# Channel-major matmuls regrouped: two of 512 columns, then two of 256, across two output blocks

## The diff under test

Form A gets a function of its own, `alternate`. It lists the pairs of a tile, with the two output blocks in turn where the tile has both, and issues them in groups of two: the two 512-column matmuls, then the two 256-column ones. In the down projection the two pairs of a group are of the same block, and the eleventh stands alone. The other forms are as before. Ring, semaphores and evictions stay as they are.

```diff
--- before.py
+++ after.py
@@ -353,6 +353,26 @@
         def no_evict(c):
             pass
 
+        def alternate(eng, p, pair, s, c, t):
+
+            mats = p.mats(c, t)
+            last = None
+            if len(mats) == 2:
+                order = [(mats[b], q) for q in range(len(mats[0][1])) for b in (0, 1)]
+            else:
+                order = [(mats[0], q) for q in range(len(mats[0][1]))]
+            for g in range(0, len(order), 2):
+                for (b, ks, width, col, first, final), q in order[g:g + 2]:
+                    kt, k = ks[q]
+                    w = slice(kt * width + col, kt * width + col + P)
+                    eng.matmul(G[:, 2 * pair + b, :], hi[:, s, w], p.rhs(k), start=first and q == 0, stop=False)
+                for (b, ks, width, col, first, final), q in order[g:g + 2]:
+                    kt, k = ks[q]
+                    w = slice(kt * width + col, kt * width + col + P)
+                    last = eng.matmul(G[:, 2 * pair + b, 0:TOK], lo[:, s, w], p.rhs(k)[:, 0, :], start=False,
+                                      stop=final and q == len(ks) - 1)
+            return last
+
         def pe_phase(eng, name, between=None, norm=None, halves=None):
 
 
@@ -377,15 +397,13 @@
                     if name.startswith("down") and c == 0 and t < 2:
                         eng.wait_ge(h_lo, HB // 2 * int(name[-1]) + (6 if t == 0 else 11))
                     last = None
-                    for b, ks, width, col, first, final in p.mats(c, t):
+                    if p.form == "A":
+                        last = alternate(eng, p, pair, s, c, t)
+                    for b, ks, width, col, first, final in p.mats(c, t) if p.form != "A" else ():
                         bank = 2 * pair + b
                         for q, (kt, k) in enumerate(ks):
                             st, sp = first and q == 0, final and q == len(ks) - 1
-                            if p.form == "A":
-                                w = slice(kt * width + col, kt * width + col + P)
-                                eng.matmul(G[:, bank, :], hi[:, s, w], xhl(k), start=st, stop=False)
-                                last = eng.matmul(G[:, bank, 0:TOK], lo[:, s, w], xhl(k)[:, 0, :], start=False, stop=sp)
-                            elif p.form == "N":
+                            if p.form == "N":
                                 w = slice(kt * width + col, kt * width + col + P)
                                 out = G[:, 2 * pair + b // 2, b % 2 * TOK:(b % 2 + 1) * TOK]
                                 eng.matmul(out, hi[:, s, w], xhl(k)[:, 0, :], start=st, stop=False)
```

## The computation

```python
def first_block(x, ...):
    h = rmsnorm(x, norm1_gain[l])
    proj = h @ w_in[l]                       # 2048 -> 7176
    ...
    x = x + jnp.concatenate([o_a, o_b], axis=-1) @ w_out[l]
    h = rmsnorm(x, norm2_gain[l])
    x = x + conv_ffn(h, w_ffn_gate[l], w_ffn_up[l], ...)   # 2048 -> 5632, twice, and back
    ...
def second_block(x, mem, ...):
    for i in range(2):
        if i == 1:
            k_blocks, v_blocks, k_mean = moba_shared_kv(h, w_kv_shared)
        u = h @ w_in[i]                      # 2048 -> 4096
        ...
        branch = multiscale_pool(...) if i < 1 else moba_attention(...)
        mem_o = memory_attention(mem_q, mem, w_mem_kv[i])
        y = mixed @ w_out[i]
        h = layer_norm(DEEPNORM_ALPHA * h + y, ln_g[i], ln_b[i])
```

## Baseline

| quantity | value |
|---|---|
| time, median of 3 runs | 2138.14 us (2138.12 to 2150.66) |
| the profiled execution: its own time, its span | 2133.87 us, 2132.1 us |
| granted TensorE clock, mean | 0.982 of full speed |
| TensorE matmul busy | 2046.8 us, 96% |
| TensorE weight load busy | 1783.6 us, 84% |
| VectorE busy, ScalarE busy | 1274.9 us (60%), 880.3 us (41%) |
| chain that ended last: TensorE | 93% |
| of it the 512-column matmuls of form A (line 386) | 48% |
| of it the 256-column matmuls of form A (line 387) | 25% |
| mean DMA rate | 175 GB/s |

### Its profile

One profiled execution on the slowest core, in us unless ns is written; L12 is line 12 of the kernel. 1 busy time (PEld: TensorE's weight loads), 2 busy tenths in 40 slices (PEclk: granted clock), 3 DMA queues, 4 the chain that ended last, 5 costly groups with the idle time before them and its releaser, 6 DMA issues.

```text
span 2132.1 us, 26159 instructions
## 1 busy us (share of the span) xinstructions
PE 2046.8 (96%) x11467; PEld 1783.6 (84%) x11467; DVE 1274.9 (60%) x1120; ACT 880.3 (41%) x779; POOL 32.1 (2%) x54
## 2 busy tenths in 40 slices
PE   7999999999889999999999999899999799999996
PEld 6888898888778888888888888788887688888885
DVE  4566555456576666556666655556866553566655
ACT  5445444443444444334444433333433334334532
POOL 1000000000000000000000000000000200000001
PEclk9999999999989999999999999899999899999998
DMA  8566545535545565676655567456465355654551
GB/s 280 178 217 195 161 139 159 161 124 188 177 158 182 194 197 153 189 211 197 197 194 183 156 188 225 126 160 191 147 194 177 111 186 180 185 149 139 199 196 60
DMA packets 378061, 373.38 MB, mean 175 GB/s; under 512 B 6398, under 2 KB 348219, under 8 KB 376923
## 3 DMA queue, kind: packets, MB, share of 16 engines
q1 hardware_dynamic: 376544, 365.19, 55.3%
q0 software_dynamic: 944, 6.36, 0.8%
q10 hardware_dynamic: 459, 0.16, 0.0%
HBM read 367.49 MB, written 4.19 MB: 174 GB/s over the span
## 4 chain that ended last, share of the span: by engine, by line
PE 93%; DVE 4%; ACT 2%; issue 1%; POOL 1%; DVEq 0%; ACTq 0%; POOLq 0%
PE G L386 48%; PE G L387 25%; PE G L397 4%; PE G L399 4%; PE G L398 4%; PE SB L611 2%; PE TB L509 1%; DVE hl_ring L338 1%; ACT hl_ring L335 1%; PE OB L632 1%; DVE xres L566 0%; DVE ringscr L1540 0%; PE OB L635 0%; PE TB L887 0%; DVE arena L489 0%
## 5 line engine op out<-in xcount | busy, mean ns | idle before, releaser
L386 PE MATMUL G<-ahl,hl_ring 128*128 128x512 f32 x3648 | 1283.4, 396 | 38.1 <-issue 31.9
L338 DVE TENSOR_TENSOR hl_ring<-raw,hl_ring 128x2048 fp32r<-128x2048 f32 (+1 forms) x364 | 786.7, 2164 | 503.8 <-ACT hl_ring L335 502.4
L387 PE MATMUL G<-ahl,hl_ring 128*128 128x256 f32 x3648 | 1021.4, 280 | 0.0
L335 ACT ACTIVATE hl_ring<-raw 128x2048 fp32r<-128x2048 f32 (+1 forms) x364 | 658.9, 1812 | 602.5 <-PE G L387 485.7
L386 PEld LDWEIGHTS G<-ahl,hl_ring 128*128 128x128 f32 x3648 | 686.9, 188 | 196.3 <-issue 40.3
L387 PEld LDWEIGHTS G<-ahl,hl_ring 128*128 128x128 f32 x3648 | 691.4, 190 | 0.4 <-issue 0.2
L386 PE MATMUL G<-hhl,hl_ring 128*128 128x512 f32 x704 | 244.2, 392 | 0.0
L387 PE MATMUL G<-hhl,hl_ring 128*128 128x256 f32 x704 | 196.1, 278 | 0.0
L386 PEld LDWEIGHTS G<-hhl,hl_ring 128*128 128x128 f32 x704 | 131.8, 187 | 29.8
L387 PEld LDWEIGHTS G<-hhl,hl_ring 128*128 128x128 f32 x704 | 132.6, 188 | 0.0
L397 PE MATMUL G<-hl_ring,ahl 128*128 128x512 f32 x256 | 100.2, 392 | 0.0
(11 more groups left out here) (289 smaller groups left out, 1521.9 us busy)
## 6 DMA issues: line engine op xcount, KB each, us to landing
raw<-in_w_in SPq DMA_DIRECT2D x120, 1024.0 KB, 5.5
raw<-in_w_out SPq DMA_DIRECT2D x48, 1024.0 KB, 5.5
raw<-in_w_ffn_gate SPq DMA_DIRECT2D x44, 1024.0 KB, 5.1
raw<-in_w_ffn_up SPq DMA_DIRECT2D x44, 1024.0 KB, 5.2
raw<-in_w_ffn_down SPq DMA_DIRECT2D x64, 704.0 KB, 4.9
raw<-in_w_kv_shared SPq DMA_DIRECT2D x24, 1024.0 KB, 5.2
raw<-in_w_mem_kv SPq DMA_DIRECT2D x16, 1024.0 KB, 7.5
raw<-in_pool_w SPq DMA_DIRECT2D x4, 576.0 KB, 3.9
```

The lines of the kernel that those rows point to most:

```text
L335: eng.activation(hi[:, s, 0:size], raw[:, r, 0:size], ACT.Copy).then_inc(hi_ready, 1)
L338: eng.tensor_tensor(lo[:, s, 0:size], raw[:, r, 0:size], hi[:, s, 0:size].bitcast(F32), ALU.subtract).then_inc(lo_ready, 1)
L386: eng.matmul(G[:, bank, :], hi[:, s, w], xhl(k), start=st, stop=False)
L387: last = eng.matmul(G[:, bank, 0:TOK], lo[:, s, w], xhl(k)[:, 0, :], start=False, stop=sp)
```

## On the chip

The edit hardly moved the run time (-0.45%).

| | before | after |
|---|---|---|
| median of 20 runs each | 2147.83 us | 2136.82 us |
| lowest and highest | 2137.78 to 2151.78 us | 2134.95 to 2138.65 us |
| the profiled execution: its own time, its span | 2133.87 us, 2132.1 us | 2136.57 us, 2134.8 us |

The ratio of the times is 0.9955, 95% interval 0.9944 to 0.9966: the changed kernel is 0.45% faster. Two things in the table do not fit a saving of work. The profiled execution of before was shorter than the profiled one of after, and before's times spread over 14 us, after's over less than 4.

A forecast was written before the change was run, and what follows sets the result against it. TensorE was taken to bound the kernel by start-to-start spacing: 228 + 231 + 120 + 115 = 694 ns a group against 693, some 2 to 3 us on 2138, so 2140 us expected, between 2124 and 2152.

The forecast's parts named there:

- the sum: Channel-major projections: 228 + 231 + 120 + 115 = 694 ns per new four against 693 before, 2 to 3 us of 2138.
- the period of before: Old order in channel-major projections: 346.7 ns a pair, read from twelve pairs in 4.16 us; two pairs 693 ns.
- the new group: Two 512s then two 256s in the channel-major projections: 694 ns, for each of about 2,272 groups of four.
- The two borrowed steps: Successions taken from elsewhere in the kernel: 512 to 512 at 228 ns, 256 to 256 at 120 ns.
- The two ways out: Channel-major groups might differ from 694 ns: some 10 us faster, or 11 ns more each and 2164 us.
- The way to slower: Second 256 loads weights under a 256 alone: 130 ns, not 120; 2164 us. Slower by over 1%: 0.07.
- The way to faster: In the new groups, 256s step at 115 ns and both steps after a 512 at 228; some 10 us faster.
- writing to two PSUM banks in turn: In the channel-major projections, spacing does not move at a bank change, so this should give nothing by itself.

## Review

### Why the prediction was wrong, and what held

**What was measured.** The median fell from 2147.83 to 2136.82 us, ratio 0.9955 (0.9944 to 0.9966). The prediction was 2140 us, no change, with a sum that made the new order 2 to 3 us slower. The time lies inside the range that was given, but the kernel got faster, beyond its interval. That 2140 is so near 2136.82 is luck: the sum stood on 2138.14 us, the median of three runs of before, two of which were low ones; the median of 20 is 2147.83 us.

**The main cause.** Before, the stream of alternating 512- and 256-column matmuls ran at one of two periods, 346.7 or 353.3 ns a pair, at the same granted clock and with waits that differ by 1 us, and kept it until something interrupted it. Two executions of the unchanged kernel show it: in one the MLP's 2,112 pairs took 733.6 us and the whole 2133.87 us, in the other 748.0 us and 2150.32 us. Over 27 later runs of it the times went from 2133.30 to 2153.64 us, with a median of 2144.18. With two 512s and then two 256s there is one period, 348.3 ns, the same run takes 738.1 us, and the times stay within 3.7 us. The gain in the median is the difference between a mixture of 346.7 and 353.3 and a steady 348.3; that the timed runs of before are such mixtures is inferred from the traced ones. Against before at its best nothing is gained: 2134.95 us is the lowest time after, 2133.30 us the lowest before.

**The step that failed: the period of before.** The sum set 694 ns for a new group against 693 ns for two pairs of before. It took the 693 from one stretch in which the run had the short period, and applied it to all 4,608 pairs. The pairs that ran at 353.3 ns, about 840 in the first traced execution and about 3,360 in the slower one, were left out. The numbers were in reach: a stretch in the last layer of the same trace had 13 pairs in 4.59 us, 353 ns each, and the profiled execution, 2133.87 us, was below all three timed runs, 2138.12 to 2150.66 us. These three were the first sign that the kernel has more than one speed, and the prediction did not ask what made them differ.

**The term that was mis-sized: the new group.** The sum had 228 + 231 + 120 + 115 = 694 ns, by rows from the token-major and the pool projection. Measured means in the new stream are 233 from 512 to 512, 233 from 512 to 256, 115 from 256 to 256 and 116 from 256 to 512, 697 ns. Against the short period the new group thus costs 3 to 4 ns more and not 1. The two borrowed steps missed by 5 ns each in opposite directions, which hid the error in the sum. A step depends on more than its two widths; in one trace of before the very same step from 512 to 256 has a mean of 230 to 232 or of 236 to 237 ns, by the period that its run has.

**The two ways out.** The way to slower did not happen: a second 256 whose weights are loaded under a 256 alone was feared at 130 ns; it took 115. The way to faster, some 10 us if the second 256 steps at 115 and both steps behind a 512 at 228, met the 11 us by its number only: the 256 did step at 115, but the steps behind a 512 took 233, and the group came to 697 ns and not to less than 693. Its own terms, 228 + 228 + 115 + 115 = 686 ns, would have made 16 us and not 10.

**What held.** That writing to two PSUM banks in turn gives nothing by itself: with the turn alone and the old order of widths the kernel took 2142.90 us, ratio 1.0008 (0.9986 to 1.0030), with both periods back. The grouping alone, one block after the other, took 2137.94 us, ratio 0.9971 (0.9955 to 0.9988), at 349 ns a pair. The waits hardly moved, as forecast: TensorE waited 31.9 us for issue before and after, and 65.0 and 63.8 us in all.

**What stays open.** Why the alternation has two periods, and why the grouped order has one, was not shown. Weight load, operand reads or write-back into PSUM may be behind it; no run here tells these apart. Nor is it shown what picks the period. Behind the attention heads' matmuls it was the same at the same place in both traces of before and in the one with 18 small matmuls added. It differed between executions behind a wait of 0.2 to 1.3 us and where a run starts at the granted clock 0.50 and the clock rises within it, as in the MLP: the rise came after five pairs in the faster execution and after seven in the slower one. The grouped order had its one period whether the rise fell into a 512 or into a 256. Open too are the times of before between 2139 and 2146 us, 12 of 47, which the long run in one period throughout does not give.

### What to carry to other kernels

Before a sum goes by the spacing in one stretch, read the spacing in several, and compare the profiled execution's time with the timed ones: a spread of 0.6% at an unchanged clock is itself a finding. In this TensorE-bound stream the order of wide and narrow matmuls changed the period with no wait to be seen, through the spacing alone, and a single added matmul could shift the run into the other period up to the next interruption. Where times come in more than one level, a change may be worth its effect on the mixture alone, so medians of many runs are needed, and one profile of each kernel can show the opposite sign, as it did here (spans of 2132.1 us before and 2134.8 us after).

### What the runs showed of the hardware

At a granted clock of 1.00, the 2.4 GHz level, a stream of 128x128 weights with 512 and 256 moving columns in turn has periods of 346.7 and 353.3 ns. Most of the difference is in the step that follows the 512: over the MLP's run its mean was 230.8 ns in the one execution and 236.3 in the other, that of the step that follows the 256 115.8 and 117.0. One added matmul of 128x128 between two pairs moved such a run from the one period to the other in five of 18 places and left it as it was in the others. The order 512, 512, 256, 256 had 348.3 ns a pair in runs of whole groups and 348.5 over the MLP's, part of whose tiles have an odd number of pairs.

The Trainium skill, "TensorE: Matmul & The Clock Gate", section "Back-to-back issue gap", gives for 512 columns 518 cycles at 2.4 GHz, 216 ns, as the isolated gap, and 131 ns as the sustained spacing. Here the spacing from 512 to 512 is 228 ns in the token-major projections and 233 ns in the grouped order, with the kernel's fp32r operands; the measurement decides, and it lies above both figures.
